# A decoder layer on eight cores: normed y in the place of q and u, attention steps on wider lags

### What does this kernel compute?

```
x = x + 0.5 * swiglu(rmsnorm(x, g1), w_gate1, w_up1, w_down1)          # 1024 -> 2816 -> 1024
h = rmsnorm(x, gm)
q, k, v, u, z = split(h @ w_in + b_in)                                  # 512, 128, 128, 512, 512
y_attn = sliding_window_sink_attention(q, k, v, sinks)                  # window 128, 8 heads of 64, 2 KV heads
y_gmlp = gelu(u) * (tril(w_s) @ layernorm(gelu(z)) + b_s)               # per chunk of 128 tokens, 8 groups
y = concat(rmsnorm(y_attn, ga), rmsnorm(y_gmlp, gg))
x = x + (y @ w_out + b_out)
x = x + 0.5 * swiglu(rmsnorm(x, g2), w_gate2, w_up2, w_down2)
out = rmsnorm(x, gf)
```

### Which lines change?

The normed y goes to the place of q and u (a block's q and u have been read by then), so that `hm_sb` is free for the second tile's norm at once. Each step of a block gets a lag of its own, wider than before, by a table for each tile and block. The second tile's norm, projections and the first tile's output projection are set in new slots. The halo's normed x goes to `pn_sb`, and its k and v come after the first tile's. The three places of `wm_sb` are given to whichever unit finds one free earliest, in place of a fixed list.

```diff
+LAG = {"S0": 0, "S1": 2, "X": 4, "N": 4, "gm": 5, "T": 6, "M": 7, "PV": 9, "sq": 10, "st": 11, "ap": 12}
+BLOCKS = {
+    0: [LAG | {"gm": 6}, LAG, LAG | {"M": 8, "PV": 10, "sq": 12, "st": 13, "ap": 14},
+        LAG | {"X": 5, "N": 5, "gm": 6, "T": 8, "M": 10, "PV": 12, "sq": 14, "st": 15, "ap": 16}],
+    1: [LAG | {"gm": 6}, LAG, LAG, LAG | {"M": 8, "PV": 10, "sq": 12, "st": 13, "ap": 14}],
+}
+FIRST = {0: (8, 12, 16, 20), 1: (41, 45, 49, 53)}
...
-            slots[base + 4 * i + half][0:0] = [("S", n, half), ("C", n, half)]
...
-        for lag, step in ((3, ("X", n)), (3, ("N", n)), (6, ("T", n)), (6, ("gm", n)), (7, ("M", n)), (8, ("PV", n)),
-                          (10, ("sq", ("y", n), 0)), (10, ("sq", ("y", n), 1)), (11, ("st", ("y", n), 0)),
-                          (11, ("rs", ("y", n))), (12, ("ap", ("y", n)))):
...
+            slots[at[f"S{half}"]][0:0] = [("S", n, half), ("C", n, half)]
...
 def mixer_slots(p, t0, t1):
...
-    projections(slots, t0, base + 5)
-    attention(slots, t0, base + 8)
-    b = base + 8 + 25
-    slots[b - 2] += [("sq", ("nm", t1), 0)]
-    slots[b - 1] += [("st", ("nm", t1), 0), ("sq", ("nm", t1), 1)]
-    slots[b] += [("st", ("nm", t1), 1), ("rs", ("nm", t1))]
-    slots[b] += [("wo", t0, dm) for dm in range(4)]
-    slots[b + 1] += [("wo", t0, dm) for dm in range(4, 8)]
-    slots[b + 2] += [("ap", ("nm", t1), 0)]
-    slots[b + 3] += [("ap", ("nm", t1), 1)]
-    projections(slots, t1, b + 4)
-    attention(slots, t1, b + 7)
...
+        slots[6] += [("k", "h"), ("v", "h")]
+    for at, step in ((5, ("k", t0)), (5, ("v", t0)), (6, ("q", t0, 0)), (7, ("q", t0, 1)), (8, ("u", t0, 0)),
+                     (9, ("z", t0, 0)), (10, ("z", t0, 1)), (11, ("u", t0, 1)), (11, ("ln", t0))):
+        slots[at].append(step)
+    attention(slots, t0, 0)
+    norm_steps(slots, ("nm", t1), 30)
+    for at, step in ((35, ("k", t1)), (35, ("v", t1)), (36, ("z", t1, 0)), (37, ("z", t1, 1)), (38, ("ln", t1))):
+        slots[at].append(step)
+    slots[38] += [("wo", t0, dm) for dm in range(4)]
+    slots[39] += [("wo", t0, dm) for dm in range(4, 8)]
+    for at, step in ((39, ("q", t1, 0)), (40, ("q", t1, 1)), (41, ("u", t1, 0)), (42, ("u", t1, 1))):
+        slots[at].append(step)
+    attention(slots, t1, 1)
+    norm_steps(slots, ("n2", t0), 60)
+    slots[69] += [("wo", t1, dm) for dm in range(4)]
+    slots[70] += [("wo", t1, dm) for dm in range(4, 8)]
+    norm_steps(slots, ("n2", t1), 71)
...
-    q_sb = sb("q_sb", [128, 4, 512], BF16)
-    u_sb = sb("u_sb", [128, 4, 512], BF16)
+    qu_sb = sb("qu_sb", [128, 2, 4, 512], BF16)
+    q_sb, u_sb = qu_sb[:, 0, :, :], qu_sb[:, 1, :, :]
...
-    SLOT_OF = {"wk": lambda u: 2, "wqc": lambda u: u[2], "wuc": lambda u: 2, "wo": lambda u: (0, 1, 2, 0)[u[2]]}
...
-        elif u[0] == "wz":
-            places = [("m", 0), ("m", 1)]
         else:
-            places = [("m", SLOT_OF[u[0]](u))]
+            free_at = [PLACE[held["m", i]] if ("m", i) in held else -1 for i in range(NWM)]
+            if u[0] == "wz":
+                first = min((0, 1), key=lambda i: max(free_at[i:i + 2]))
+                places = [("m", first), ("m", first + 1)]
+            else:
+                places = [("m", min(range(NWM), key=lambda i: free_at[i]))]
...
-            pool.h.tensor_tensor(hm_sb[:, :, c0:c0 + 128].rearrange("p (a c) t -> p a c t", a=2),
+            pool.h.tensor_tensor(qu_sb[:, :, :, c0:c0 + 128],
...
-                m = pe.h.matmul(po, w[:, kk, (dm % 2) * 128:(dm % 2 + 1) * 128], hm_sb[:, kk, :],
+                m = pe.h.matmul(po, w[:, kk, (dm % 2) * 128:(dm % 2 + 1) * 128], qu_sb[:, kk // 4, kk % 4, :],
```

More of the change, by code:

```diff
@@ L40, in wait_ge @@
             self.h.wait_ge(sem, val)
-def attention(slots, t, base):
+LAG = {"S0": 0, "S1": 2, "X": 4, "N": 4, "gm": 5, "T": 6, "M": 7, "PV": 9, "sq": 10, "st": 11, "ap": 12}
[5 more added lines that the diff above has]
+FIRST = {0: (8, 12, 16, 20), 1: (41, 45, 49, 53)}
@@ L47, in attention @@
+def attention(slots, t, which):
     for i in range(4):
         n = 4 * t + i
+        at = {k: FIRST[which][i] + lag for k, lag in BLOCKS[which][i].items()}
         for half in range(2):
-            slots[base + 4 * i + half][0:0] = [("S", n, half), ("C", n, half)]
-    for i in range(4):
-        n = 4 * t + i
-        for lag, step in ((3, ("X", n)), (3, ("N", n)), (6, ("T", n)), (6, ("gm", n)), (7, ("M", n)), (8, ("PV", n)),
-                          (10, ("sq", ("y", n), 0)), (10, ("sq", ("y", n), 1)), (11, ("st", ("y", n), 0)),
-                          (11, ("rs", ("y", n))), (12, ("ap", ("y", n)))):
-            slots[base + 4 * i + lag].append(step)
@@ L59, in projections @@
[L59 to L64, removed]
+            slots[at[f"S{half}"]][0:0] = [("S", n, half), ("C", n, half)]
+        for name, step in (("X", ("X", n)), ("N", ("N", n)), ("gm", ("gm", n)), ("T", ("T", n)), ("M", ("M", n)),
+                           ("PV", ("PV", n)), ("sq", ("sq", ("y", n), 0)), ("sq", ("sq", ("y", n), 1)),
+                           ("st", ("st", ("y", n), 0)), ("st", ("rs", ("y", n))), ("ap", ("ap", ("y", n)))):
+            slots[at[name]].append(step)
@@ L67, in mixer_slots, with norm_steps @@
+def norm_steps(slots, key, at):
+    slots[at] += [("sq", key, 0)]
+    slots[at + 1] += [("st", key, 0), ("sq", key, 1)]
+    slots[at + 2] += [("st", key, 1), ("rs", key)]
+    slots[at + 3] += [("ap", key, 0)]
+    slots[at + 4] += [("ap", key, 1)]
 def mixer_slots(p, t0, t1):
     slots = [[] for _ in range(76)]
-    base = 0
+    norm_steps(slots, ("nm", t0), 0)
     if p == 1:
[L72 to L82, removed]
-    projections(slots, t0, base + 5)
-    attention(slots, t0, base + 8)
-    b = base + 8 + 25
@@ L86, in mixer_slots @@
-    slots[b - 2] += [("sq", ("nm", t1), 0)]
-    slots[b - 1] += [("st", ("nm", t1), 0), ("sq", ("nm", t1), 1)]
-    slots[b] += [("st", ("nm", t1), 1), ("rs", ("nm", t1))]
-    slots[b] += [("wo", t0, dm) for dm in range(4)]
-    slots[b + 1] += [("wo", t0, dm) for dm in range(4, 8)]
-    slots[b + 2] += [("ap", ("nm", t1), 0)]
-    slots[b + 3] += [("ap", ("nm", t1), 1)]
-    projections(slots, t1, b + 4)
-    attention(slots, t1, b + 7)
-    e = b + 7 + 25
-    slots[e] += [("wo", t1, dm) for dm in range(4)]
@@ L97, in mixer_slots @@
[L97 to L103, removed]
+        slots[2] += [("sq", ("nm", "h"), 0)]
+        slots[3] += [("st", ("nm", "h"), 0), ("sq", ("nm", "h"), 1)]
+        slots[4] += [("st", ("nm", "h"), 1), ("rs", ("nm", "h"))]
@@ new lines, in mixer_slots @@
+        slots[5] += [("ap", ("nm", "h"))]
+        slots[6] += [("k", "h"), ("v", "h")]
[6 more added lines that the diff above has]
+        slots[at].append(step)
@@ L258, in build_program @@
     xh = yr_sb.rearrange("p b k t -> p (b k t)")[:, 0:1024].rearrange("p (k t) -> p k t", k=8)
-    wm2 = wm_sb[:, 0:2, :].rearrange("p s (c w) -> p s c w", c=8)
     def semaphore(name):
@@ L362, in unit_of @@
         if step[0] == "z":
-            return ("wz", step[1])
+            return ("wz", step[1] // 2)
         if step[0] in ("u", "q"):
@@ L672, in k @@
                 pe.wait_ge(*AP_DONE["nm", t][d])
-                m = pe.h.matmul(pk[:, 0:n], w[:, d, :], hm_sb[:, d, 0:n], start=d == 0, stop=d == 7)
+                m = pe.h.matmul(pk[:, 0:n], w[:, d, :], (pn_sb if t == "h" else hm_sb)[:, d, 0:n], start=d == 0, stop=d == 7)
             m.then_inc(p_k, 1)
@@ L685, in v @@
                 for d in range(8):
-                    m = pe.h.matmul(pv[:, j * 128:(j + 1) * 128], hm_sb[:, d, j * 128:(j + 1) * 128], w[:, d, :],
+                    m = pe.h.matmul(pv[:, j * 128:(j + 1) * 128],
+                                    (pn_sb if t == "h" else hm_sb)[:, d, j * 128:(j + 1) * 128], w[:, d, :],
                                     start=d == 0, stop=d == 7)
@@ L692, in z @@
             _, t, pair = step
-            landed(unit_of(step))
+            s = landed(unit_of(step))
+            wm2 = wm_sb[:, s:s + 2, :].rearrange("p s (c w) -> p s c w", c=8)
             pe.wait_ge(c_brow, 16)
@@ L948, in ap @@
                     if kind == "nm":
-                        dest = hm_sb[:, r, c0:c1]
+                        dest = (pn_sb if t == "h" else hm_sb)[:, r, c0:c1]
                     elif kind == "nf":
```

### Where does the old version spend its time?

How to read it: one execution, slowest core, us unless ns; L and a number is a source line. 1 busy time by engine, 2 the same in 40 slices (tenths; PEclk the granted TensorE clock), 3 DMA queues, 4 the chain that set the end, 5 groups by cost and what they waited for, 6 DMA issues and landing times.

```text
span 1266.1 us, 17854 instructions; the slowest of 8 cores (1259.9 to 1266.1 us)
## 1 busy us (share of the span) xinstructions
PE 1205.0 (95%) x6474; PEld 594.1 (47%) x6474; DVE 522.5 (41%) x915; ACT 409.3 (32%) x553; POOL 189.4 (15%) x220
## 2 busy tenths in 40 slices
PE   6999999999999799999899999899998999999996
PEld 4466666654444344444344444344443444444445
DVE  3422332244346623375643365443755421241145
ACT  3311011224265222455323555215454122202203
POOL 0010000000011511014300124301143000000000
PEclk9999999999999899999999999999999999999998
DMA  8398343423464325644354643356444444464454
GB/s 176 80 175 181 57 68 67 86 48 59 73 110 80 63 48 86 115 75 71 66 88 79 106 80 68 56 101 117 68 73 70 72 68 69 86 136 70 83 117 133
DMA packets 37220, 111.55 MB, mean 88 GB/s; under 512 B 4112, under 2 KB 10768, under 8 KB 37136
## 3 DMA queue, kind: packets, MB, share of 16 engines
q0 software_dynamic: 24080, 92.65, 43.7%
q1 hardware_dynamic: 11824, 17.21, 4.6%
q10 hardware_dynamic: 1232, 0.56, 0.2%
HBM read 194.65 MB, written 8.39 MB: 160 GB/s over the span
## 4 chain that ended last, share of the span: by engine, by line
PE 81%; DMA 5%; DVE 5%; ACT 4%; issue 3%; POOL 1%; ACTq 0%; DVEq 0%; SPq 0%; POOLq 0%
PE psf L607 22%; PE psf L583 22%; PE psf L587 21%; PE psm L788 4%; DMA wm_sb<-win 3%; PE psm L699 2%; PE psm L722 2%; PE psm L635 2%; PE psm L711 1%; DVE x_sb L955 1%; DMA wf_sb<-wdn 1%; DVE pc_sb L1062 1%; PE psm L686 1%; DMA yr_sb<-xT 1%; ACT L847 1%
## 5 line engine op out<-in xcount | busy, mean ns | idle before, releaser
L583 PE MATMUL psf<-h_sb,wf_sb 128*128 128x512 bf16 (+1 forms) x1488 | 330.2, 365 | 0.0
L587 PE MATMUL psf<-h_sb,wf_sb 128*128 128x512 bf16 (+1 forms) x1488 | 328.5, 364 | 0.0
L607 PE MATMUL psf<-a_sb,wf_sb 128*128 128x512 bf16 (+2 forms) x1606 | 319.6, 357 | 2.3 <-DVE x_sb L985 1.2
L976 DVE TENSOR_TENSOR a_sb<-silu_sb,psf 128x512 bf16<-128x512 bf16 (+1 forms) x198 | 127.3, 643 | 409.9 <-PE psf L587 334.6
L857 ACT ACTIVATE silu_sb<-psf 128x512 bf16<-128x512 f32 (+1 forms) x198 | 111.1, 561 | 379.5 <-PE psf L583 372.4
L607 PEld LDWEIGHTS psf<-a_sb,wf_sb 128*128 128x128 bf16 x1606 | 156.9, 99 | 153.6 <-issue 13.9
L587 PEld LDWEIGHTS psf<-h_sb,wf_sb 128*128 128x128 bf16 x1488 | 145.6, 98 | 152.6
L583 PEld LDWEIGHTS psf<-h_sb,wf_sb 128*128 128x128 bf16 x1488 | 142.5, 98 | 149.8 <-issue 8.5
L985 DVE SCALAR_TENSOR_TENSOR x_sb<-psf,x_sb 128x512 f32<-128x512 f32 (+1 forms) x152 | 91.0, 604 | 166.4 <-PE psf L607 166.4
L478 POOL DMA_DIRECT2D wf_sb<-wup x85 | 45.8, 539 | 520.7 <-PE psf L587 314.0
L857 ACT ACT_TABLE_LOAD x39 | 50.0, 1283 | 116.7 <-PE psf L583 110.5
(11 more groups left out here) (96 smaller groups left out, 802.6 us busy)
## 6 DMA issues: line engine op xcount, KB each, us to landing
wf_sb<-wup POOLq DMA_DIRECT2D x85, 512.0 KB, 5.2
wf_sb<-wdn POOLq DMA_DIRECT2D x31, 704.0 KB, 6.9
wm_sb<-win POOLq DMA_DIRECT2D x28, 512.0 KB, 7.2
wm_sb<-wout POOLq DMA_DIRECT2D x16, 512.0 KB, 6.0
outT<-x_sb SPq DMA_DIRECT2D x24, 256.0 KB, 5.5
x_sb<-xT SPq DMA_DIRECT2D x2, 2048.0 KB, 14.4
x_sb<-xT SPq DMA_DIRECT2D x8, 384.0 KB, 5.5
outT<-x_sb SPq DMA_DIRECT2D x16, 128.0 KB, 1.9
```

The costliest lines, as they stand in the source:

```text
L583: m = pe.h.matmul(pg[:, 0:n], w[:, 0, d, :], h_sb[:, d, c0:c0 + n], start=d == 0, stop=d == 7)
L587: m = pe.h.matmul(pu[:, 0:n], w[:, 1, d, :], h_sb[:, d, c0:c0 + n], start=d == 0, stop=d == 7)
L607: m = pe.h.matmul(po[:, 0:n], w[:, l, k * 128:(k + 1) * 128], a_sb[:, l, c0:c0 + n], start=l == 0, stop=l == 10)
L976: dve.h.tensor_tensor(a_sb[:, lf % 11, c0:c0 + n], silu_sb[:, g % 2, 0:n], BANK["up", g][:, 0:n], ALU.mult).then_inc(d_a, 1)
```

### How fast was the old version?

| | |
|---|---|
| time, median of 3 runs | 1267.77 us (1267.24 to 1268.85) |
| the profiled execution: time, span of its slowest core | 1267.68 us, 1266.1 us |
| spans of the 8 cores | 1259.9 to 1266.1 us |
| mean granted clock of TensorE, by core | 0.981 to 0.988 |
| busy: TensorE, VectorE, ScalarE, GpSimd | 1205.0, 522.5, 409.3, 189.4 us |
| chain that ended last | TensorE 81%, DMA 5%, VectorE 5%, ScalarE 4% |
| pass 1 and 2, 330 to 1005 us | TensorE busy 639.8 of 675 us |

### Did it help?

Change in run time: -3.0%.

The changed kernel takes 1230.08 us (median of 4 runs, 1229.54 to 1230.66) where the kernel before took 1267.51 us in the same comparison: ratio 0.9701, 95% interval 0.9687 to 0.9716, or 37.4 us less. The forecast was 1247 us, in a range of 1235 to 1260 us. In some executions of any of these kernels the cores of one half of the chip run at a lower clock; ratios and intervals leave these out, the medians given with the experiments include them.

What follows compares the result with a forecast made beforehand. The prediction took TensorE to bound the kernel, busy 95% of the span; 1267.8 us less 25 of stalls and 6 of clock, plus 10 of new costs, gave about 1247 us, range 1235 to 1260.

Steps and rivals of the forecast that it cites:

- 25 us of stalls gone: In the two mixer passes, about 25 of 27.8 us of TensorE's waits for scores, masked weights and normed y would go.
- 6 us of clock regained: In the mixer, half of the clock's losses after TensorE's idle time, estimated at 6 us, would come back.
- 10 us of new costs: In the two mixer passes, new waits for z's weights, the output projection's second weight and norm rows would add some 10 us.
- steps one slot apart among short down groups: In the mixer passes, all three waits, 27.8 us, come from a block's steps standing one slot apart, mostly among short down groups.
- the prediction's 4.6 us behind the longest stall: After the longest stall the clock stood at 0.50 and 0.59 for ten microseconds, some 4.6 us of lost work.
- the output projection's weight: In each of the two mixer passes, the output projection's second weight also waits for z, costing 2 us a pass.
- the norm's rows: In each mixer pass, the k projection starts before the norm has all its rows, costing 2 us a pass.
- The z term: First mixer pass, second tile: z's 7.2 us load, 2.2 us covered, stalls about 5 us, against 3.1 us of z waits before.

### Why the prediction had the direction right and the size too small

The main cause of the measured 37.4 us is the stall of the weighted sum behind its masks, with the clock that such stalls cost. In the kernel before it was 10.3 us of TensorE's idle time; taking that stall alone out of it, by putting the mask ahead of the gating, gave 18.3 us, half of the whole gain. Taking it out in another way, with the scores two slots apart and the exponent and the division one slot later, gave 18.4 us, and both together 19.1 us. In the changed kernel, giving the spare slot between mask and weighted sum back cost 20.5 us. The prediction said 25 us of stalls gone, 6 us of clock regained, 10 us of new costs: 21 us in all.

- **That some 25 of 27.8 us of three waits would go** (11.8 us for scores, 10.3 us for masks, 5.7 us for the normed y): right. 1.9 us are left, and 25.9 us went.
- **That these waits came of steps one slot apart among short down groups**: right for the scores as a wait, wrong for the masks. VectorE stood 3.7 us in the gating of the same block, waiting for GpSimd to end its norm of y in that buffer; the masks behind it then ran beside GpSimd's next norm of y, in the longest stall at 2.8 us each in place of 0.68. With the order of mask and gating swapped and no lag of mask or weighted sum wider, the wait was gone. Wider lags alone, set so that the masks fell beside GpSimd's norm in twelve of the sixteen blocks, made the kernel 24 us slower (1292.4 us). The changed kernel's masks run beside GpSimd even more than before (42.7 us for the 32 of them, 26.4 before), just in the six blocks whose mask was set later, and what makes that harmless is the second slot between mask and weighted sum. The mask of the other ten blocks and most transposes keep their slot, and the gating of most blocks stands a slot earlier, so not every step got a wider lag. VectorE waits for GpSimd nowhere in the gating of the changed kernel (7.7 us before): the division stands a slot later, and GpSimd norms the older y ahead of it and not behind it (for the fourth block the norm starts at 417.8 us, the division at 425.3 us).
- **That each of the three waits could be counted at its own length**: wrong for the scores. In the kernel before, with the masks' stall out, moving the scores apart changed the time by less than 1 us (1249.4 to 1248.6 us): 7.9 of 11.2 us of waiting moved to the transposes, and of the 4.5 us of idle time that it saved, 3.9 us were lost again in busy time, at a lower clock. In the changed kernel, putting the scores together again cost 3 to 4 us. The count held for the whole change, where all three waits went together; it would not have held for a part of it.
- **That half of the mixer's clock loss, 6 us, would come back**: too small, and a step that failed. The loss over 300 to 1000 us went from 13.7 to 1.7 us, so 12 us; that counts the idle part of a drop too, as the prediction's 4.6 us behind the longest stall did, and of busy time alone it is 9.5 us. TensorE's busy time over the whole span fell by 14.4 us. The drops stand behind stalls: with the two longest stalls partly filled with useless matmuls, the drop behind the second was gone on all eight cores, and the kernel was 2.8 us faster. Nearly all of the waits went, and with them nearly all of the drops, and not half.
- **That 10 us of new costs would come** (z's weights 5 us in place of 3, the output projection's weight and the norm's rows 2 us a pass each): hardly any came. This is the step that failed most: on the slowest core these terms came to 1.1 us (z's wait 3.0 us for 3.1, the output projection's wait for weights 1.2 us, the k projection's none). On the other cores z and the output projection waited none to 6.2 us together. The z term rested on a misreading: the change makes the two tiles of a pass share one load of z's weights (`("wz", step[1] // 2)` where it was `("wz", step[1])`, a line that the excerpt ahead leaves out), so there is no load between k and z of the second tile; the profile has 24 loads of that kind where there were 28. With a load for each tile put back, the stall stood where it was foretold, 7.3 us long, and the kernel took 1241.1 us, 11 us more. The k projection waited 1.9 us in the kernel before and nothing after; no run shows why.

With 12 us for the clock and 1 us of costs in place of 6 and 10 the sum would have been 36 us, near the measured 37.4 us. That it comes so close is in part luck: the norm's squares (2.2 us more of waiting) and the k projection (1.9 us less) stand in no term of it and cancel.

What a run has not split: from the 1248.6 us of the kernel before with scores apart and mask first, to 1230.1 us. The traces show between the two 7.2 us less of the transposes' waits and 5.7 us less of waits for the normed y, and fewer clock drops. On the mean of the eight cores, over 300 to 1000 us, the idle time went from 21.7 to 11.0 us and the clock's loss from 5.4 to 0.4 us. That the wider spacing in the up slots and the earlier boundary between the tiles give these is argued from the lines, and which gives how much was not tried.

In the timelines the masks, which have two inputs in SBUF, end 0.5 to 0.6 us behind each of GpSimd's operations, while VectorE's down-group update, with one input in PSUM, took its usual 0.68 us beside the same GpSimd work. That agrees with a rule of the Trainium skill, page "SBUF — State Buffer", section "Who interferes with whom": a VectorE instruction with two inputs in SBUF contends with a GpSimd instruction that reads SBUF, and the one that comes second waits until the first is done. Who came first can't be told from the records: the first mask is shown 0.33 us ahead of the GpSimd operation that it seems to wait for.

### What carries over to other kernels?

A wait in a profile names the last operation before it, here the masks; look one operation further back on that engine's own order before choosing the cure, since the masks stood behind a gating that waited for a third engine, and a swap of two steps did half of the change's work. Count a stall of TensorE with the clock lost behind it, and a set of stalls by taking one out at a time: one was worth 18 us at 10 us of length, another, of 11 us, less than 1 us. A wider lag is no cure by itself: it can set a step beside another engine's work that slows it, as the lags alone did (24 us slower). When a schedule is moved, look at what each VectorE operation with two SBUF inputs will run beside on GpSimd, and give its reader a slot to spare.

### What did the runs show of the hardware?

- VectorE's product of two bf16 tiles in SBUF (128x1024) took 0.68 us alone and up to 2.91 us beside GpSimd's 128x1024 products of f32 tiles (1.9 us, and 2.4 to 2.6 us); a 128x512 f32 product of two SBUF tiles took 2.29 us in place of 0.69 us in the same company.
- TensorE's granted clock fell to its lower level, 0.50 of 2.4 GHz, behind some quite short stalls: after 1.9 us of idling in 410 to 415 us of the kernel before, the next five microseconds had 0.66. Another 1.8 us stall of the same kind, at 379 us, had no drop behind it.
- With the longest stall partly filled, the 2.7 us of idling that were left had a drop to 0.58 behind them on core 2 and none on core 3, in one execution of one kernel. Seven of the eight cores had one. Behind the second stall, filled down to about 1 us of idling, none had.
